# Seven-product blocks from the third slab of the wide MLP stages on

**Trace summary.** One profiled execution on the slowest core, in us unless ns is written; L12 is line 12 of the kernel. 1 busy time (PEld: TensorE's weight loads), 2 busy tenths in 40 slices (PEclk: granted clock), 3 DMA queues, 4 the chain that ended last, 5 costly groups with the idle time before them and its releaser, 6 DMA issues. The chain is left out here.

```text
span 1807.8 us, 25253 instructions
## 1 busy us (share of the span) xinstructions
PE 1772.7 (98%) x9832; PEld 1478.7 (82%) x9832; DVE 1114.5 (62%) x1573; ACT 824.5 (46%) x1381; POOL 239.3 (13%) x234
## 2 busy tenths in 40 slices
PE   8999999999999999999999999999999999999999
PEld 6887789888889998877887778789988877876677
DVE  4775366666588756666522468688846676533763
ACT  4433455555335654334452454236753354544540
POOL 2001133433000000010000244000010000101600
PEclk9999999999999999999999999999999999999999
DMA  5333100000132344333132200232354343330001
GB/s 162 93 93 93 47 13 13 1 1 1 61 95 96 99 133 156 120 122 106 58 93 93 70 1 1 94 94 94 117 179 136 105 140 111 128 117 24 24 1 70
DMA packets 102553, 147.17 MB, mean 81 GB/s; under 512 B 5073, under 2 KB 70817, under 8 KB 102192
## 3 DMA queue, kind: packets, MB, share of 16 engines
q1 hardware_dynamic: 95472, 121.45, 21.1%
q0 software_dynamic: 6976, 24.27, 4.1%
HBM read 143.61 MB, written 2.10 MB: 81 GB/s over the span
## 5 line engine op out<-in xcount | busy, mean ns | idle before, releaser
L279 DVE TENSOR_TENSOR wlo<-raw,whi 128x1024 fp32r<-128x1024 f32 x166 | 199.1, 1236 | 279.1 <-ACT whi L273 278.7
L300 PE MATMUL bk<-act_hi,whi 128*128 128x512 f32 (+1 forms) x880 | 324.0, 368 | 0.3 <-DVE wlo L762 0.3
L302 PE MATMUL bk<-act_hi,wlo 128*128 128x512 f32 (+1 forms) x880 | 321.1, 365 | 0.0
L301 PE MATMUL bk<-act_lo,whi 128*128 128x512 f32 (+1 forms) x880 | 321.0, 365 | 0.0
L300 PE MATMUL bk<-whi,act_hi 128*128 128x512 f32 x768 | 305.2, 397 | 6.2 <-DVE act_lo L505 5.0
L302 PE MATMUL bk<-whi,act_lo 128*128 128x512 f32 x768 | 304.8, 397 | 0.0
L301 PE MATMUL bk<-wlo,act_hi 128*128 128x512 f32 x768 | 302.8, 394 | 0.0
L273 ACT ACTIVATE whi<-raw 128x1024 fp32r<-128x1024 f32 x166 | 168.7, 1055 | 254.2 <-PE bk L302 212.7
L300 PEld LDWEIGHTS bk<-act_hi,whi 128*128 128x128 f32 x880 | 165.8, 188 | 31.2 <-issue 1.1
L301 PEld LDWEIGHTS bk<-act_lo,whi 128*128 128x128 f32 x880 | 165.9, 188 | 29.6 <-issue 1.0
L302 PEld LDWEIGHTS bk<-act_hi,wlo 128*128 128x128 f32 x880 | 165.8, 188 | 29.4
(11 more groups left out here) (442 smaller groups left out, 3124.5 us busy)
## 6 DMA issues: line engine op xcount, KB each, us to landing
raw<-in_mlp_w SPq DMA_DIRECT2D x100, 512.0 KB, 4.2
raw<-in_a_w_in SPq DMA_DIRECT2D x32, 512.0 KB, 4.1
work<-in_mlp_w SPq DMA_DIRECT2D x28, 512.0 KB, 4.4
work<-in_w_mod POOLq DMA_DIRECT2D x24, 512.0 KB, 3.9
raw<-in_b_w_in SPq DMA_DIRECT2D x24, 512.0 KB, 3.9
raw<-in_w_in SPq DMA_DIRECT2D x14, 512.0 KB, 4.1
raw<-in_a_w_out SPq DMA_DIRECT2D x8, 512.0 KB, 3.7
raw<-in_b_w_out SPq DMA_DIRECT2D x8, 512.0 KB, 4.1
```

The source lines that it names most:

```text
L279: nc.vector.tensor_tensor(wlo[b][:, hs], src[hf][:, :], whi[b][:, hs], ALU.subtract).then_inc(w_ready, 1)
L300: nc.tensor.matmul(acc, lhs_hi, rhs_hi, start=first, stop=False, skip_group_check=True)
L301: nc.tensor.matmul(acc, lhs_hi, rhs_lo, start=False, stop=False, skip_group_check=True)
L302: return nc.tensor.matmul(acc, lhs_lo, rhs_hi, start=False, stop=last, skip_group_check=True)
```

**Old kernel.**

| | us |
|---|---|
| median of 3 runs (lowest, highest) | 1809.57 (1807.15, 1812.96) |
| time of the profiled execution | 1809.57 |
| its span in the profile | 1807.8 |
| TensorE matmul busy | 1772.7 (98%) |
| TensorE weight load busy | 1478.7 (82%) |
| VectorE busy | 1114.5 (62%) |
| ScalarE busy | 824.5 (46%) |
| VectorE busy in 530 to 548 / 548 to 565 / 565 to 580 us | 14.32 of 18 / 16.23 of 17 / 12.05 of 15 |
| ScalarE busy in the same stretches | 9.12 / 6.66 / 9.77 |
| TensorE matmul busy in the same stretches | 18.00 / 17.00 / 15.00 |

**Reference program.**

```python
def _sq_relu_mlp(h, w1, w2):
    a = jax.nn.relu(jnp.matmul(h, w1))
    return jnp.matmul(a * a, w2)

def first_block(x, ...):
    for i in range(DEPTH):            # DEPTH = 2
        m = _mixer_gdn(...) if i % 2 == 0 else _mixer_gla(...)
        x = _layernorm(DEEPNORM_ALPHA * x + m, ln1_g[i], ln1_b[i])
        x = _layernorm(DEEPNORM_ALPHA * x + _sq_relu_mlp(x, mlp_w1[i], mlp_w2[i]), ln2_g[i], ln2_b[i])
    return x
...
def reference(x, ...):
    x = first_block(x, ...)
    return second_block(x, ...)       # modulated attention and pooling block
```

**Patch.** The range of slabs made with seven products starts at slab 2 instead of slab 4. The program orders of ScalarE and VectorE at the head of the stage are rewritten: the ordinary splits of slabs 2 and 3 and their evictions and squares go away, the weight sums of slab 2 come between the activation sums, and the squares of slabs 0 and 1 go behind the last activation part. TensorE waits for each of the four `t_lo` ahead of the product that uses it, no longer for all four ahead of `p6`. The function `pe_wino` is otherwise unchanged.

```diff
--- before.py
+++ after.py
@@ -1656,7 +1656,7 @@
             mm.then_inc(slab_used, 1)
 
 
-        WINO = range(4, 14)
+        WINO = range(2, 14)
         H = S // 2
         raw_wino = [raw_slab[:, :], work[:, 10752:12800]]
         raw_odd = [raw_wino[1][:, i * SLAB // 2:(i + 1) * SLAB // 2] for i in range(2)]
@@ -1667,7 +1667,7 @@
         t_half = (slice(0, H), slice(H, S))
 
         def wino_vector():
-            names = ["t"] * 10 + ["t_lo"] * 4 + "s3 s1 s2 s4 s23_lo s3 s1".split()
+            names = ["t"] * 5 + "s3 s1 s2 s4 s23_lo".split() + ["t"] * 3 + ["t_lo"] * 3 + ["t"] * 2 + "t_lo s3 s1".split()
             for n in WINO:
                 more = n + 1 in WINO
                 names += "s14_lo c11".split() + "s2 s4".split() * more + ["c22"] + ["s23_lo"] * more + ["c21"]
@@ -1675,7 +1675,7 @@
             return names
 
         def wino_scalar():
-            names = ["t_hi"] * 4 + ["s23_hi"]
+            names = ["t_hi"] * 2 + ["s23_hi"] + ["t_hi"] * 2
             for n in WINO:
                 more = n + 1 in WINO
                 names += "s14_hi p1".split() + ["relu"] * (n > WINO[0]) + "p6 p7".split() + ["s23_hi"] * more
@@ -1759,14 +1759,20 @@
             pe.wait_ge(WK.sem, WK.at("p1", i))
             pe.wait_ge(WV.sem, WV.at("s23_lo", i))
             if n == WINO[0]:
-                pe.wait_ge(WV.sem, WV.at("t_lo", 4 * L + 3))
+                pe.wait_ge(WV.sem, WV.at("t_lo", 4 * L))
             WT.inc(product("p6"), "p6")
+            if n == WINO[0]:
+                pe.wait_ge(WV.sem, WV.at("t_lo", 4 * L + 1))
             WT.inc(product("p7", True), "p7")
             pe.wait_ge(WK.sem, WK.at("p6", i))
             pe.wait_ge(WV.sem, WV.at("s14_lo", i))
+            if n == WINO[0]:
+                pe.wait_ge(WV.sem, WV.at("t_lo", 4 * L + 2))
             WT.inc(product("p5"), "p5")
             pe.wait_ge(WK.sem, WK.at("p7", i))
             pe.wait_ge(w_ready, w_count(L, n) + 2)
+            if n == WINO[0]:
+                pe.wait_ge(WV.sem, WV.at("t_lo", 4 * L + 3))
             product("p4").then_inc(acc_ready, 1)
             pe.wait_ge(WV.sem, WV.at("c22", i))
             product("p3").then_inc(slab_used, 1)
@@ -1864,21 +1870,17 @@
                     nc.scalar.activation(hid[:, 2 * n + j, :], bk[2 * (n % 2) + j][:, :], ACT.Relu).then_inc(acc_free, 1)
 
             def split(n):
-                split_hi(act, PH[name][0] // 2 + n // 2, n % 2, src=raw_odd if n in (3, 15) else raw)
-
+                split_hi(act, PH[name][0] // 2 + n // 2, n % 2, src=raw_odd if n == 15 else raw)
+
+            n = WINO[0]
             act_t_high(act, L, 0)
             act_t_high(act, L, 1)
             evict(0)
-            split(2)
+            act_w_first(act, L, n)
+            act_w_s23(act, L, n)
             act_t_high(act, L, 2)
             act_t_high(act, L, 3)
             evict(1)
-            split(3)
-            evict(2)
-            n = WINO[0]
-            act_w_first(act, L, n)
-            act_w_s23(act, L, n)
-            evict(3)
             act_w_last(act, L, n)
             for n in WINO:
                 act_wino(act, L, n)
@@ -1991,29 +1993,26 @@
                     nc.vector.tensor_tensor(tile, tile, tile, ALU.mult).then_inc(hid_ready, 1)
 
             def split(n):
-                split_lo(dve, PH[name][0] // 2 + n // 2, n % 2, src=raw_odd if n in (3, 15) else raw)
+                split_lo(dve, PH[name][0] // 2 + n // 2, n % 2, src=raw_odd if n == 15 else raw)
 
             dve.wait_ge(act_ready, 8 * (2 * L + 1) + 8)
+            n = WINO[0]
             dve_t_sum(dve, L, 0)
             dve_t_sum(dve, L, 1)
-            square(0)
-            split(2)
-            dve_t_sum(dve, L, 2)
-            dve_t_sum(dve, L, 3)
-            square(1)
-            split(3)
-            for i in range(4):
-                dve_t_low(dve, L, i)
-            n = WINO[0]
             for s in ("s3", "s1", "s2", "s4"):
                 dve_w_sum(dve, L, n, s)
-            square(2)
             dve_w_first(dve, L, n)
             dve_w_s23(dve, L, n)
+            dve_t_sum(dve, L, 2)
+            for i in (1, 2, 0):
+                dve_t_low(dve, L, i)
+            dve_t_sum(dve, L, 3)
+            dve_t_low(dve, L, 3)
+            square(0)
+            square(1)
+            dve_w_last(dve, L, n)
             for s in ("s3", "s1"):
                 dve_w_sum(dve, L, n + 1, s)
-            square(3)
-            dve_w_last(dve, L, n)
             for n in WINO:
                 dve_wino(dve, L, n)
             split(15)
```

**Estimate beforehand.** TensorE was taken to bound the kernel in `up`. Late operands, net of saved work, cost 8.8 us per layer: 1809.57 + 2 x 8.8 = 1827.2 us; predicted 1827.5 us, range 1822 to 1835.

**Effect.**

| | before | changed |
|---|---|---|
| median (lowest, highest), us | 1809.47 (1807.15, 1812.96), 6 runs | 1826.77 (1825.19, 1831.09), 6 runs |
| span of the profiled execution, us | 1807.8 | 1824.6 |
| TensorE matmul busy, us | 1772.7 | 1771.4 |

What follows compares the result with a forecast made beforehand.

Steps and rivals of the forecast that it cites:

- The saving of 1.4 us for each slab turned: Two slabs per layer change to seven products, 11.24 to about 9.85 us each, removing 5.6 us of TensorE work.
- The start of `p6`: In slab 2, `p6` must wait for ScalarE's copy of `p1`, behind `t_hi` 3 and VectorE's last activation sum, until 552.7.
- The forecast pause of 9.6 us: In slab 2, TensorE stands still 9.6 us before `p6`, from the end of `p2` at 543.1.
- further waits of 1.2 us before `p5` and 0.6 us before `p3`: In slab 2, `p5` waits another 1.2 us for VectorE's `s14_lo`, ready at 556.7; `c22` costs some 0.6 us more.
- a doubt that widened its range upward: A pause of nearly 10 us may also cost some granted clock; no size given, it widens the range upward.
- The same loss in both layers: Slab 3 ends 8.8 us later in the first layer, and the same loss comes again in `up1`.

**Why the prediction was right.**

- Main cause, shown. The change lets TensorE reach the first seven-product slab 22 us earlier, and the operands made by VectorE and ScalarE are not there: TensorE stood still 9.2 us before the product `p6` in each of the two MLPs, 18.4 us in all. Slow matmuls after the pause added to it, the saved work took from it, and the kernel became 17.3 us slower. With the VectorE work ahead of it cut from ten activation-sum operations per layer to four (the low parts of the activations left out), 9.4 of the 17.3 us came back; with that and a better order of the same two engines all of them did, and the kernel took 1806.12 us, 2.4 us less than before.
- The saving of 1.4 us for each slab turned, 5.6 us in all, was forecast from the trace before (11.24 against 9.85 us per slab). It holds where seven-product slabs come 9.86 us apart, and it was there in the changed kernel, only covered by the pause: 9.2 us of pause, 1.9 of slow matmuls and 0.3 of wider spacing, less 2.8, come to 8.6 of the 8.8 us measured in the first MLP. Where the pauses were removed, with short sums and a better order, 1.8 and 1.7 us of at most 2.8 us per layer could be seen.
- The start of `p6` was forecast as the end of a chain through ScalarE's order: last activation sum, `t_hi` 3, two evictions, `w_last`, `s14_hi`, copy of `p1`. Counted from VectorE's first sum it was put 25.5 us later; it came after 25.05. The forecast pause of 9.6 us was 9.2.
- The queue of VectorE is the deeper cause, not the copy's place. With the copy moved ahead, `p6` started 6.9 us earlier and TensorE stood before `p5` instead; the kernel took 1829.75 us, no less than the changed one. With `s14_lo` moved ahead and the squares moved back as well it took 1819.41 us: this order gives back 6.6 of the 17.3 us. The remaining 10.7 us are operands that VectorE and ScalarE still deliver late, and in the second MLP also 2.7 us of slow matmuls. That no order of the full work could do better is not shown.
- One step was right in its sum, but not in what filled it: behind the pause, further waits of 1.2 us before `p5` and 0.6 us before `p3` were forecast. In the changed kernel neither appears. In their place the granted clock fell to 0.50 during the pause, and 18 matmuls after it took 4.01 us instead of 2.14, 1.9 us more; by then `s14_lo` and `c22` were ready. The prediction had no term for this, only a doubt that widened its range upward. That the slow matmuls took just the time of the forecast waits is luck. With the pause filled by unneeded matmuls the clock stayed at 1.00, waits of 0.83 us before `p5` and about 0.2 us before `p3` appeared, and the time was 1826.37 us against 1826.77. In the traces TensorE reached slab 3 0.4 and 0.2 us sooner in the two layers. So in the changed kernel the clock adds about half a microsecond in all, and the measured times cannot tell that from nothing.
- The same doubt was right for other orders. With the copy moved ahead, the second pause ended right before `p5`, nothing else was late behind it, and 18 and 28 slow matmuls (1.8 and 2.8 us) put the end of slab 4 off.
- The same loss in both layers was forecast, 8.8 us each to the end of slab 4; it was 8.79 and 8.39.
- The Trainium skill, page "TensorE: Matmul & The Clock Gate", Part 1, says that the gate knows only two levels, and that the throttled one is the default which activity lifts. The trace agrees: 1.00 before the pause, 0.50 from 546 us on, 1.00 again from 556 us, and values between only in stretches that contain the step.

**What to carry to other kernels.**

Work that is cheap for the busiest engine because other engines prepare its operands has a deadline. Before such a stage is extended towards its start, lay the preparing engine's operations in program order end to end from where it can begin, and compare with when the first product wants each of them. Here VectorE's order delivered the last operand of `p5` 28.9 us after VectorE began, and TensorE, had it not stood before, would have wanted it after some 19 us (an estimate: `p1` began after 12.8 us, and four products of 1.42 us stand before `p5`), although VectorE is busy only 62% of the whole span. When one wait is removed, look at once for the next operand out of the same queue. A pause that is only split in two need not be cheaper: here, with the copy moved ahead, the clock came down in both parts, and slab 4 ended 1.0 and 2.2 us later by the traces.

**What the runs showed of the hardware.**

- Where TensorE's pause was filled with 36 matmuls per layer, `p6` started at the same time and the clock held. Whether the clock matters depends on whether the slow matmuls are on the path. In the changed kernel 1.9 us of slower matmuls in the first layer covered waits that would have stood there otherwise, and put the start of slab 3 off by 0.4 us. With the copy of `p1` moved ahead, 1.8 us of slower matmuls behind the last wait put the end of slab 4 off by all of it: `p5` started 0.8 us earlier than in the changed kernel, and slab 4 ended 1.0 us later.
- The spacing of the 128x256 matmuls in the seven-product slabs is not the same in all executions, at granted clock 1.00. In a whole stage the slabs came 9.86, 9.97 or 10.08 us apart. The changed kernel had 9.97 in `up0` and 9.86 in `up1`, and in a second execution of the same program 9.97 in both, as ScalarE's `s14_hi` rows of `up1` show:

```profile
1233.34 1.06 ACT L1808 ACTIVATE whi<-work 128x1024 fp32r<-128x1024 f32 x1 [0.85 <-PE bk L302]
1243.30 1.06 ACT L1808 ACTIVATE whi<-work 128x1024 fp32r<-128x1024 f32 x1 [0.85 <-PE bk L302]
1253.27 1.06 ACT L1808 ACTIVATE whi<-work 128x1024 fp32r<-128x1024 f32 x1 [0.85 <-PE bk L302]
```

  Over twelve slabs 0.11 us each make 1.3 us per layer, nearly half of the 2.8 us that the change can bring. It does not belong to the program, since the same program showed both. What sets it stays open.
- These spacings are 117, 119 and 120 ns per matmul. The same page of the Trainium skill, section "Back-to-back issue gap", gives 262 cycles for 256 columns at the full clock for an isolated gap, 109 ns as an estimate worked out from it. The section says itself that in a stream of weight loads and matmuls both set the spacing. No stretch of seven-product slabs read here comes down to 109 ns; each of these matmuls has its own weight load of 188 ns on record. The measurement decides.
